# The third expert product with two of its four contraction blocks as stacked high and low parts

## The edit

The contraction of the third product has four blocks of 128. Blocks 2 and 3 stay in full float32 (zT_whole). Blocks 0 and 1 are computed as the first two products are: ScalarE writes the high parts of their weights (w2_hi) after the SiLU, GpSimd the low parts (w2_lo), VectorE the low part of z (z_lo), and TensorE makes two fp32r passes for each block and half. The weight parts use the four buffers of the first two products, so that an expert now takes ten buffers in turn instead of eight, and the starting buffer alternates (first_sub). Since the two halves of a bank now hold terms to be added, ScalarE copies the lower half of both banks (y_lower) and VectorE adds the upper half for both (y_sum); before, each of them copied one bank.

```diff
@@ -162,7 +162,8 @@
         CHUNK = 4 * KD * CW
         HALF = P // 2
         assert CAP == HALF
-        XW, ZW = KD * P, JF * HALF + HALF
+        XW, ZW = KD * P, JF * P
+        ZS = JF // 2
         MHL = 4 * (XW + ZW)
         sizes = {"ring": SLOTS * CHUNK, "gw": CHUNK, "cp": 4 * 2 * 4 * CG, "ra": max(CHUNK + MHL, 8 * KD * T),
                  "xcy": 4 * KD * TG, "hg": 4 * KD * T, "lru": 4 * 4 * 4 * TG, "xrp": 4 * 2 * (TG + 3),
@@ -184,7 +185,8 @@
         h_hl = over("h_hl", "ra", [P, 2, KD, T], F32R)
         mod_sb = over("mod_sb", "ra", [P, 3, 2, D])
         x_stack = over("x_stack", "ra", [P, KD, P], F32R)
-        zT_buf = over("zT_buf", "ra", [P, ZW], offset=4 * XW)
+        zT_stack = over("zT_stack", "ra", [P, ZS, P], F32R, offset=4 * XW)
+        zT_whole = over("zT_whole", "ra", [P, JF - ZS, P], offset=4 * (XW + ZS * P))
         slot5 = over("slot5", "ra", [P, KD * CW], offset=MHL)
         hs_hl = over("hs_hl", "gw", [P, 2, KD, T], F32R)
...
@@ -532,16 +536,30 @@
 
         def quarters_of(e, w):
 
-            return e * 8 + 4 * w
+            if isinstance(e, int) and e == 0:
+                return 4 * w
+            return e * (2 * 4 + ZS) + (4 * w - ZS)
+
+        def quarters_w2(e):
+
+            if isinstance(e, int) and e == NE - 1:
+                return NE * (2 * 4 + ZS) - ZS
+            return e * (2 * 4 + ZS) + 2 * (2 * 4)
+
+        def first_sub(s, e0=False):
+
+            return 0 if e0 or s == 1 else 2
+
+        assert ZS == 2 and MSUBS == 4
 
         def moe_sub(j):
 
             return sub3[:, :, :] if j == SUBS else subs[:, j, :, :]
 
-        def moe_write_lo(eng, e, w, c, js=range(4)):
-
-            for j in js:
-                sub = moe_sub(j)
+        def moe_write_lo(eng, e, w, c, q0):
+
+            for j in range(4):
+                sub = moe_sub((q0 + j) % MSUBS)
                 eng.wait_ge(moe_hi, quarters_of(e, w) + j + 1)
                 eng.tensor_tensor(sub[:, 1, :], moe_slots[slot_of(c)][:, j * QUART:(j + 1) * QUART],
...
@@ -592,16 +610,15 @@
 
             def split_by(e, w):
 
-                eng.wait_ge(moe_lo, quarters_of(e, w) + 4)
+                eng.wait_ge(moe_lo, e * 8 + (4 * w + 4))
 
             def multiplied_by(e):
 
-                eng.wait_ge(y_done, e * 2 + 2)
+                eng.wait_ge(moe_used, quarters_w2(e) + ZS)
 
             def store(e, s):
 
-                eng.wait_ge(y_a, e + 1)
-                eng.wait_ge(y_v, e + 1)
+                eng.wait_ge(y_v, e * 2 + 2)
                 count = eng.value_load(counts[0:1, bass.ds(e, 1)], min_val=0, max_val=T)
                 with eng.If(count > FEW):
...
@@ -709,10 +726,18 @@
                 with eng.If(count <= FEW):
                     rows(FEW)
 
+            def w2_lo(e, s, c):
+
+                for j in range(ZS):
+                    sub = moe_sub((first_sub(1 - s) + j) % MSUBS)
+                    eng.wait_ge(moe_hi, quarters_w2(e) + j + 1)
+                    eng.tensor_tensor(sub[:, 1, :], moe_slots[slot_of(c)][:, j * QUART:(j + 1) * QUART],
+                                      sub[:, 0, :].bitcast(F32), ALU.subtract).then_inc(moe_lo2, 1)
+
             for q in PQ:
                 write_lo(eng, q, lo_p)
 
-            moe_write_lo(eng, 0, 0, 1)
+            moe_write_lo(eng, 0, 0, 1, 0)
 
             wait_read(eng, ("list",))
             eng.wait_ge(flag_ready, 1)
@@ -720,10 +745,16 @@
                 eng.wait_ge(h2_out[t], 16)
             for s in range(2):
                 gather(s, s, all_rows=True)
-            with eng.Fori(1, PAIRS) as i:
+            for e in range(2, 4):
+                eng.wait_ge(xg_used, e - 1)
+                gather(e, e % 2)
+            with eng.Fori(2, PAIRS) as i:
                 for s in range(2):
+                    w2_lo(i * 2 + (s - 4), s, 5 if s == 0 else 2)
                     eng.wait_ge(xg_used, i * 2 + (s - 1))
                     gather(i * 2 + s, s)
+            for e in range(NE - 4, NE):
+                w2_lo(e, e % 2, 0 if e == NE - 1 else 5 if e % 2 == 0 else 2)
 
             eng.wait_ge(flag_ready, 1)
...
@@ -941,11 +972,11 @@
                     mm = eng.transpose(bank[b][:, m * P:(m + 1) * P], rows[:, k, :], ident[:, :])
                 mm.then_inc(xg_used, 1)
 
-            def rows_times(e, w, out):
+            def rows_times(e, w, out, q0):
 
                 for j in range(4):
-                    eng.wait_ge(moe_lo, quarters_of(e, w) + j + 1)
-                    sub = moe_sub(j).rearrange("p x (k n) -> p x k n", k=2)
+                    eng.wait_ge(moe_lo, e * 8 + (4 * w + j + 1))
+                    sub = moe_sub((q0 + j) % MSUBS).rearrange("p x (k n) -> p x k n", k=2)
                     for kk in range(2):
                         k = 2 * j + kk
                         eng.matmul(out[:, :], x_stack[:, k, :], sub[:, 1, kk, :], start=(k == 0), stop=False)
@@ -953,21 +984,31 @@
                                         start=False, stop=(k == KD - 1))
                     mm.then_inc(moe_used, 1)
 
-            def z_times(i, c, e, first):
+            def z_times(i, c, e, q0, first):
 
                 eng.wait_ge(zT_in, e + 1)
                 if first:
                     eng.wait_ge(zT_pad, 1)
                 else:
-                    eng.wait_ge(y_a, e)
-                    eng.wait_ge(y_v, e)
+                    eng.wait_ge(y_v, e * 2)
                 eng.wait_ge(moe_landed[slot_of(c)], moe_count(i, c))
                 w = moe_slots[slot_of(c)].rearrange("p (j n) -> p j n", j=JF)
                 for half in range(2):
-                    for j in range(JF):
-                        mm = eng.matmul(bank[4 + half][:, :], zT_buf[:, j * HALF:j * HALF + P],
-                                        w[:, j, half * 512:(half + 1) * 512], start=(j == 0), stop=(j == JF - 1))
-                    mm.then_inc(y_done, 1)
+                    for j in range(ZS, JF):
+                        eng.matmul(bank[4 + half][:, :], zT_whole[:, j - ZS, :],
+                                   w[:, j, half * 512:(half + 1) * 512], start=(j == ZS), stop=False)
+                eng.wait_ge(zT_lo, e + 1)
+                for j in range(ZS):
+                    eng.wait_ge(moe_lo2, e * ZS + j + 1)
+                    sub = moe_sub((q0 + j) % MSUBS)
+                    for half in range(2):
+                        cols = slice(half * 512, (half + 1) * 512)
+                        eng.matmul(bank[4 + half][:, :], zT_stack[:, j, :], sub[:, 1, cols], start=False, stop=False)
+                        mm = eng.matmul(bank[4 + half][:, :], zT_stack[:, j, :], sub[:, 0, cols],
+                                        start=False, stop=(j == ZS - 1))
+                        if half == 0 and j == ZS - 1:
+                            mm.then_inc(y_done, 1)
+                    mm.then_inc(moe_used, 1)
 
             def transpose_z(e):
                 eng.wait_ge(z_ready, e + 1)
@@ -983,12 +1024,13 @@
                 eng.wait_ge(x_lo_done, e + 1)
                 if not e0:
                     eng.wait_ge(h1_ready, e)
-                rows_times(e, 0, bank[2])
-                rows_times(e, 1, bank[3])
+                q0 = first_sub(s, e0)
+                rows_times(e, 0, bank[2], q0)
+                rows_times(e, 1, bank[3], q0)
                 if not last:
                     transpose_rows(e + 1, 1 - s, 16 * (i + s + 1))
                 if not e0:
-                    z_times(i, c2, e - 1, e1)
+                    z_times(i, c2, e - 1, q0, e1)
                 transpose_z(e)
 
...
@@ -1001,13 +1043,12 @@
                 expert(i, 1, 5)
             expert(PAIRS - 1, 0, 2)
             expert(PAIRS - 1, 1, 5, last=True)
-            z_times(PAIRS, 0, NE - 1, False)
+            z_times(PAIRS, 0, NE - 1, first_sub(0), False)
 
             eng.wait_ge(flag_ready, 1)
             most = eng.value_load(flag[0:1, 0:1], min_val=0, max_val=T)
             with eng.If(most > CAP):
-                eng.wait_ge(y_a, NE)
-                eng.wait_ge(y_v, NE)
+                eng.wait_ge(y_v, 2 * NE)
                 for b in range(OB):
                     for t in range(TT):
...
@@ -1315,7 +1356,7 @@
                                accum_out=rt[:, t, 33:34])
                 eng.activation(rt[:, t, 34:35], rt[:, t, 35:36], ACT.Exp).then_inc(texp_ready, 1)
 
-            def hi(i, e, w, c):
+            def hi(i, e, w, c, q0):
 
                 for j in range(4):
                     if j == 0:
@@ -1326,10 +1367,20 @@
                             wait_quarter_used(eng, last)
                     else:
                         eng.wait_ge(moe_used, quarters_of(e, w) + j - MSUBS + 1)
-                    eng.activation(moe_sub(j)[:, 0, :], moe_slots[slot_of(c)][:, j * QUART:(j + 1) * QUART],
+                    eng.activation(moe_sub((q0 + j) % MSUBS)[:, 0, :],
+                                   moe_slots[slot_of(c)][:, j * QUART:(j + 1) * QUART],
```

(87 more changed lines are left out.)

## The computation

```python
y = jnp.zeros_like(t)
for e in range(N_EXPERTS):                       # 32
    z = jax.nn.silu(t @ p['w1'][e]) * (t @ p['w3'][e])   # w1, w3: 1024 x 512
    y = y + gates[:, e:e + 1] * (z @ p['w2'][e])         # w2: 512 x 1024
```

## The kernel as it stood

| | us |
|---|---|
| median of 3 runs (range) | 1111.06 (1109.72 to 1114.17) |
| the profiled execution | 1110.57 |
| its span in the trace | 1108.6 |

### Profiler output for the unedited kernel

One profiled execution on the slowest core, in us unless ns is written; L12 is line 12 of the kernel. 1 busy time (PEld: TensorE's weight loads), 2 busy tenths in 40 slices (PEclk: granted clock), 3 DMA queues, 4 the chain that ended last, 5 costly groups with the idle time before them and its releaser, 6 DMA issues.

```text
span 1108.6 us, 12995 instructions
## 1 busy us (share of the span) xinstructions
PE 1000.8 (90%) x4193; PEld 735.5 (66%) x4193; DVE 718.9 (65%) x933; ACT 606.3 (55%) x845; POOL 329.0 (30%) x188
## 2 busy tenths in 40 slices
PE   3797988898999999998599999999999999999980
PEld 2587987798999995545556666666666665566540
DVE  4699495376024428635587778777777877777735
ACT  5664636452433328521277666666766666666623
POOL 0233451654555540030152333233233300000002
PEclk9899998899999999899599999999999999999995
DMA  9992241223344349824469999999999999999914
GB/s 347 300 272 96 76 152 66 88 77 110 118 152 150 136 152 317 323 119 176 191 240 380 405 403 397 411 409 411 390 395 414 415 380 404 414 399 404 389 77 171
DMA packets 67536, 297.18 MB, mean 268 GB/s; under 512 B 6434, under 2 KB 16898, under 8 KB 55210
## 3 DMA queue, kind: packets, MB, share of 16 engines
q1 hardware_dynamic: 62586, 282.79, 66.5%
q0 software_dynamic: 3424, 9.08, 2.6%
q10 hardware_dynamic: 1488, 4.79, 1.3%
HBM read 284.62 MB, written 12.03 MB: 268 GB/s over the span
## 4 chain that ended last, share of the span: by engine, by line
PE 69%; DVE 12%; DMA 9%; ACT 6%; issue 2%; POOL 1%; SPq 0%; ACTq 0%; DVEq 0%; POOLq 0%
PE bank L968 16%; PE bank L951 10%; PE bank L952 9%; DMA ring<-in_w 7%; PE bank L830 6%; PE bank L831 6%; PE bank L832 6%; PE bank L877 4%; PE bank L796 2%; PE bank L941 2%; PE bank L797 2%; PE bank L817 1%; DVE lru L1584 1%; DVE lru L1597 1%; PE bank L976 1%
## 5 line engine op out<-in xcount | busy, mean ns | idle before, releaser
L492 POOL TENSOR_TENSOR subs<-ring,subs 128x1024 fp32r<-128x1024 f32 x72 | 180.8, 2517 | 223.9 <-ACT subs L1078 223.9
L968 PE MATMUL bank<-ring,zT_buf 128*128 128x512 f32 x496 | 218.0, 593 | 0.0
L830 PE MATMUL bank<-h_hl,subs 128*128 128x384 f32 x512 | 178.9, 349 | 26.8 <-POOL subs L492 14.8
L831 PE MATMUL bank<-h_hl,subs 128*128 128x384 f32 x512 | 176.0, 344 | 0.0
L832 PE MATMUL bank<-h_hl,subs 128*128 128x384 f32 x512 | 175.7, 343 | 0.0
L1078 ACT ACTIVATE subs<-ring 128x1024 fp32r<-128x1024 f32 x108 | 113.0, 1059 | 99.7 <-PE bank L832 87.3
L951 PE MATMUL bank<-subs,x_stack 128*128 128x512 f32 x384 | 163.0, 424 | 4.3 <-DVE subs L546 2.7
L968 PEld LDWEIGHTS bank<-ring,zT_buf 128*128 128x128 f32 x496 | 92.1, 191 | 103.7 <-issue 103.6
L952 PE MATMUL bank<-subs,x_stack 128*128 128x512 f32 x384 | 153.3, 399 | 0.0
L546 DVE TENSOR_TENSOR subs<-ring,subs 128x1024 fp32r<-128x1024 f32 x96 | 112.0, 1220 | 46.7 <-ACT subs L1329 46.7
L699 POOL DMA_INDIRECT xcy<-h_rows,idx x32 | 122.0, 3811 | 51.0 <-issue 49.2
(11 more groups left out here) (235 smaller groups left out, 1572.2 us busy)
## 6 DMA issues: line engine op xcount, KB each, us to landing
ring<-in_w SPq DMA_DIRECT2D x64, 2048.0 KB, 19.1
gate_w<-in_w SPq DMA_DIRECT2D x16, 2048.0 KB, 22.0
slot<-in_w SPq DMA_DIRECT2D x16, 2048.0 KB, 22.6
ring<-in_w_in SPq DMA_DIRECT2D x14, 2048.0 KB, 8.2
ring<-in_w_ada SPq DMA_DIRECT2D x12, 2048.0 KB, 10.1
expert_rows<-lru SPq DMA_DIRECT2D x27, 160.0 KB
ring<-in_w_rnn_out SPq DMA_DIRECT2D x2, 2048.0 KB, 7.7
ring<-in_w_conv_out SPq DMA_DIRECT2D x2, 2048.0 KB, 7.9
```

What stands on the lines that cost most here:

```text
L492: eng.tensor_tensor(pair[:, 1], src, pair[:, 0].bitcast(F32), ALU.subtract).then_inc(done, 1)
L830: eng.matmul(ps[:, 0:T], pair[:, 1, k, :], x[:, 0, k, :], start=(k == 0), stop=False)
L831: eng.matmul(ps[:, 0:T], pair[:, 0, k, :], x[:, 1, k, :], start=False, stop=False)
L968: mm = eng.matmul(bank[4 + half][:, :], zT_buf[:, j * HALF:j * HALF + P], w[:, j, half * 512:(half + 1) * 512], start=(j == 0), stop=(j == ...
```

## A guess before measuring

TensorE looked the bound, VectorE close behind; the path would move to ScalarE and VectorE. Per expert 2.1 + 0.7 + 0.35 - 2.3 = 0.8 us, traced as 1.2; over 30 experts 25 to 40 us: 1147 us, range 1120 to 1182.

## On the chip

The kernel now needs 4.4% more time.

The changed kernel takes 1159.22 us (median of 4 runs, 1157.95 to 1160.81) beside 1110.39 us for the kernel before on the same chip: a ratio of 1.0435, with a 95% interval from 1.0405 to 1.0464. It is 48.8 us slower.

What follows compares the result with a forecast made beforehand.

Steps and rivals of the forecast that it cites:

- TensorE loses 1.5 us of work per expert, but will not set the time: Third product: half of its 6.87 us stays, eight passes replace the rest, 1.5 us less; path moves to ScalarE and VectorE.
- The third product ends only about 0.7 us earlier: After the SiLU, high parts on ScalarE and low parts on GpSimd take 6.1 us in series, then one 0.96 us block.
- VectorE's stop ahead of its sum of the second hidden product grows from 1.32 to 3.4 us: Two high parts on ScalarE precede the copy for which the hidden sum waits, adding 2.1 us per expert.
- VectorE's 0.7 us for the second half of the output and 0.35 for the low part of z are added: VectorE's extra sum (0.68 us) and subtraction (0.35, estimated) per expert; only its other two stops, 2.3 us together, absorb this.
- these four terms: VectorE, per expert: longer stop 2.1, second half 0.7, low part of z 0.35, less 2.3 for other stops: 0.8 us.
- Buffers held by the third product raise these 0.8 us to 1.2: Two of the next expert's four quarters cannot be split before the third product frees their buffers: 1.2 us per expert.
- GpSimd's low parts cost 2.52 us each, as latency only: GpSimd's low parts of the third weights, 2.52 us each, counted only in the series between SiLU and third product.
- an outcome that was given a chance of 0.06: Whole kernel: time within 0.5% of the kernel before, chance 0.06; faster by over 0.5% had 0.12, slower 0.82.
- On the other side, VectorE's slack hides all, and TensorE keeps its gain: 1089 us: Strongest opposing case: VectorE's slack hides all additions, TensorE stays the limit and keeps 0.7 us an expert; faster had 0.12.

## Review

### Why the prediction was right in its direction and wrong in its reason

The main cause of the 48.8 us is contention between VectorE and GpSimd. GpSimd's two subtractions for the low parts of the third weights, 2.4 to 2.8 us each, run while VectorE subtracts for the next expert, and one subtraction of VectorE then takes 2.73 us instead of 1.21, ending 1.1 us after GpSimd's, and the multiplication of z 0.80 instead of 0.68. That is 1.6 us per expert. With GpSimd's subtractions cut to 16 columns VectorE's cycle (the time of one expert) falls from 17.87 to 16.21 us, and the kernel takes 1108.0 us against 1110.0 for the one before. With GpSimd busy on unrelated data at nearly the same moments as well, and TensorE waiting for none of it, the time is back at 1155.2 us; at least 33 of these 47 us are longer records on VectorE, and of the other 14 a part may come from a granted clock of 0.95 to 0.98 instead of 1.00. With the same subtractions given to VectorE it takes 1133.3 us.

- *TensorE loses 1.5 us of work per expert, but will not set the time.* Right. With low parts of 16 columns, where it waits for none, the third product takes 5.31 us from its start to the transposes of z, against 6.87 before. In the stretch from 700 to 800 us TensorE was busy for 100.00 us before and 86.62 after.
- *The third product ends only about 0.7 us earlier, because high and low parts come in series after the SiLU.* The mechanism was right, the size too large: from the transposes of the rows to those of z TensorE takes 7.43 us instead of 7.75, 0.3 us less (from the start of the SiLU 7.90 instead of 8.38, 0.5 less), with 0.98 us of waiting for the second low part, which takes 2.82 us and not 2.52.
- *VectorE's stop ahead of its sum of the second hidden product grows from 1.32 to 3.4 us, since two copies now stand before it on ScalarE.* Right in its cause, 0.3 us too large: 3.08 us.
- *VectorE's 0.7 us for the second half of the output and 0.35 for the low part of z are added, and its other two stops, 2.3 us together, absorb what they can.* The two additions are 0.52 and 0.20 us by the spacing of the starts, and both other stops are gone. The sum of these four terms, forecast as 0.8 us, is therefore 1.74 + 0.52 + 0.20 - 2.34 = 0.1 us. Without contention the cycle is 16.21 us against 16.18 before, so this part of the change costs nothing. The terms that were too large are durations used as costs, while a record overlaps the next: the two copies on ScalarE, 1.05 us each, start 0.95 us apart, and the two sums of the output, 0.68 us each, take 1.20 together.
- *Buffers held by the third product raise these 0.8 us to 1.2.* They raise nothing: with low parts of 16 columns ScalarE waits 0.3 us per expert for such a buffer, and VectorE does not wait for ScalarE's copies of the next weights.
- *GpSimd's low parts cost 2.52 us each, as latency only.* This is the step that failed. It counted GpSimd as an engine of its own, whose work delays just those who wait for its result. It also delays VectorE, by 1.6 us per expert, and with about 0 us instead of 1.2 for the steps above the total came out near the measured one: 1147 us forecast, 1159 measured. That was luck, in the direction as well as in the size: by the forecast's own terms at their measured sizes the kernel would have stayed within 0.5% of the one before, as it does with low parts of 16 columns (1108.0 us), an outcome that was given a chance of 0.06.
- *On the other side, VectorE's slack hides all, and TensorE keeps its gain: 1089 us.* The slack does hide all but the contention, yet even then the gain is not there. With low parts of 16 columns VectorE itself sets a cycle of 16.21 us, as long as the one before. With high parts of 16 columns as well VectorE has room, and the kernel still takes 1108.2 us: the cycle is 15.93 us for half of the loop, then 16.7 on average, and ScalarE waits 30.6 us for weights between 850 and 1060 us; with half of the third weights loaded it stays at 15.93 and the kernel takes 1095.7 us. So TensorE's 1.5 us per expert meet a weight stream of 403 GB/s, which the prediction did not name, though the kernel before already moved 403 GB/s and waited 19.8 us for weights in the same stretch. Without that, they meet a limit at 15.93 us. By the waits it is the order of the shared buffers (ScalarE waits 1.8 us per expert for the third product to free them), which the prediction had named; no run changed that order, so this is argued and not shown.

The Trainium skill, page "SBUF — State Buffer", section "Who interferes with whom", says that a VectorE instruction with two inputs in SBUF and a GpSimd instruction that reads SBUF cannot run together, one waiting until the other has finished, while a VectorE instruction with at most one input in SBUF, outside VectorE's two-port modes, is not affected. The traces agree: beside GpSimd's subtraction the weight subtraction (two inputs in SBUF) takes 2.73 us instead of 1.21 (3.38 with only the high parts cut to 16 columns), the sum of a PSUM bank with an SBUF tile keeps its 0.68 us.

### What to carry to other kernels

Before giving work to GpSimd, look what VectorE does in the same microseconds: here a subtraction with both operands in SBUF on one engine held up the like on the other until it was done (2.73 us instead of 1.21), and the share of idle time on GpSimd's line says nothing of it. Place such work beside VectorE instructions that read PSUM (the sums that read a bank kept their 0.68 us; no run here moved the work there), or give it to VectorE itself where that has a stop to fill (here 26 us better). And before taking work off a busy TensorE, ask what else runs at the same pace: here VectorE's own list (16.21 us), the weight stream (16.7) and a limit that is probably the ring of buffers (15.93) all stood within about half a microsecond of its 16.2 us per expert.

### What was not expected of the hardware

The hold-up has no fixed loser. In the changed kernel VectorE's subtraction waits for GpSimd. With GpSimd subtracting unrelated data instead, a little later, VectorE ran four of its own back to back, 1.14 us apart, and GpSimd's one took 7.41 us, ending 2.25 us after the last of them: the waiting subtraction did not get in between two of VectorE's. It did not lose by starting late, as its record starts 0.54 us ahead of the first of the four (806.74 and 807.28), so the recorded start does not tell which of the two will wait. A short GpSimd instruction fared otherwise. Its copy of a column of 64 indices, 0.18 us before, takes 1.18 us in the changed kernel beside VectorE's subtractions (811.30 to 812.48), about one of them, and the next copy again 1.18: each ended while VectorE's back-to-back subtractions went on, and these still took 1.21 us. What lets a short one in and keeps a long one out stays open.
